# Loading the cached keys and values of a compressed-attention stage in chunks of 16 tokens instead of 8, with fewer and wider regrouping copies

## The chip, the cores and the metric

The kernel runs on one core of a Trainium2 chip, as one launch. The metric is the device time of that core in microseconds (us). One execution was also recorded by the hardware profiler; all rows shown below come from that one.

## The reference

A decoder trunk of four layers handles a prompt of 256 tokens and eight sample sequences of one token each. Layers 0 and 3 mix tokens with native sparse attention. It keeps, for every sample, 1024 past tokens in a paged cache (pages of 128 tokens, found through a page table), with four rows for each token: the raw key and value for compression, and the key and value for selection.

```
'cache_nsa_kv': (N_LAYERS_NSA, n_phys, PAGE_SIZE, 4, NSA_KV_HEADS, NSA_HEAD_DIM)   # 4 heads of 64, f32
past = kv_pages[page_table].reshape(b, past_len, 4, NSA_KV_HEADS, NSA_HEAD_DIM)
kv_all = jnp.concatenate([past, kv_cs.astype(past.dtype)], axis=1)
o_cmp, o_sel = _nsa_sparse(qg, q_pos, kv_all, cmp_pos, cmp_w1, cmp_w2, rel_bias)
```

For the compressed branch, windows of 32 tokens with a step of 16 go through a small network of two layers (`cmp_w1`, a GELU, `cmp_w2`). So each window is two neighbouring chunks of 16 tokens, and each sample has 64 chunks and 63 windows. The eight samples together give 8 pages x 8 samples x 256 KB = 16.8 MB of raw keys and values for each of the two layers.

## The kernel before

The kernel is written as a row of stages. In each stage every engine has its own program, and the stage ends when all of them have ended. The order of instructions is the order of the code, on each engine. SyncE (SP) issues nearly all transfers, all on one queue.

The stage that the change touches is `stage_nsa_compress`. It runs once in layer 0 and once in layer 3. It works through five groups `g`: groups 0 to 3 hold two samples each, that is 16 pages or 4.19 MB, and group 4 is the prompt. Each group has two rounds, one for keys (r = 0) and one for values (r = 1), so there are ten rounds `n`.

How a group is loaded (`chunk_pages`): one DMA for each page, into one of two buffers. Group 0 and 2 use the buffer `G[0]` in the arena, group 1 and 3 use `G[1]`, two free slots of the weight ring. Each buffer has two halves, one for each sample. In a half, a partition holds 8 tokens (half a chunk) of 512 floats, and page q of a sample lies on the partitions q, q + 8, q + 16, ..., 16 in all:

```
for b in range(2):
    ...
            page = cache_chunks[bass.ds(number + L * N_PHYS, 1), :, :, 0:2, :]
            fetched[g % 2].on(sp.dma_start(G[g % 2][b][q:128:PAGES],
```

The destination of one page's DMA is thus 16 partitions x 8 tokens x 512 floats. Group 0 is issued in the stage ahead, in `nsa_in_parts`, between the load of a piece of `cmp_w1` and eight copies of window rows from memory to memory; behind these comes the fifth and last unit of the input weights (`issue(sp, n0 + 5)`), which TensorE needs for the last third of its 128x512 matmuls (L1001). Group 1 is issued at the start of the stage. Groups 2 and 3 are issued when the transposes of the group that used the buffer are done (`pt_ready` at 16 and 32). The prompt's group is two DMAs of 16 neighbouring partitions x 8 tokens, issued at `pt_ready` 48. Behind it stand `key_pages(sp, l, 2)` and `key_pages(sp, l, 3)`: 16 pages each of selection keys, 128 KB a page onto 128 partitions, which only later stages read.

How a group is worked on: a step `i` is four transposes of 128x128 on TensorE (L1175) into one PSUM bank of four in turn. VectorE (L1248, the lower head of each pair) and ScalarE (L1260, the upper head) copy the bank's parts into `xt`, in the order in which the first-layer matmul reads its columns. As a partition holds half a chunk, the columns of a bank alternate between first and second halves of chunks; each engine makes four copies of 64x128 elements for a step. Two steps fill a pair of rows of `xt` (j and j + 4). So TensorE handles steps in pairs: four matmuls of 504 columns (L1222), then the eight transposes of the same pair of the next round. The first transpose of a group waits for the group's data (`fetched`), every matmul waits for the copies of its step (`pt_taken`, `pt_taken2`).

Of the kernel before, what the change touches and what calls it, by code (L numbers as in the profile page):

```python
# [17 lines left out]
ACT = mybir.ActivationFunctionType  # L18
# [4 lines left out]
SEQ = 256  # L23
# [11 lines left out]
PAGES = PAST // PAGE  # L35
N_PHYS = NB * PAGES * 5 // 4
HEADS = 16
KV = 4
# [123 lines left out]
def hybrid_trunk(nc, a, outs, consts, stop=None):  # L162
# [3 lines left out]
    with ctx:  # L166
# [707 lines left out]
        cache_pages = a["cache_nsa_kv"].rearrange("l g t r k d -> (l g) t r (k d)")  # L874
        cache_chunks = a["cache_nsa_kv"].rearrange("l g (c t) r k d -> (l g) c t r (k d)", t=CMP // 2)

# [42 lines left out]
        def compress_buffers(P):  # L919


            slots = [ring[:, (st["used"] + 2 + i) % SLOTS, :, :] for i in range(2)]
# [12 lines left out]

# [139 lines left out]
        def stage_nsa_compress(l):  # L1075
# [11 lines left out]
            rows = lambda g: 128 if g < 4 else SEQ // CMP  # L1087
            fc = [0, 256, 256, 512, 288]

# [20 lines left out]
            def regroup(i, h, t):  # L1110


                n, x = divmod(i, 8)
                jj, b = divmod(x, 2)
                R = rows(order[n][0])
                src = PS[64 * h:64 * h + 64, 4 + i % 4, t * 256:(t + 1) * 256]
                if R == 128:

                    src = src.rearrange("p (a c u q) -> p u a q c", a=2, c=8, u=2)
                    for u in range(2):  # L1120
                        dst = xt[64 * t:64 * t + 64, jj + 4 * u, :].rearrange("p (a k b q c) -> p a k b q c", a=2, k=2,
                                                                               b=2, c=8)
                        yield dst[:, :, h, b], src[:, u]
                else:
                    dst = xt[64 * t:64 * t + 64, jj + 4 * b, :].rearrange("p (a k n) -> p a k n", a=2, k=2)[:, :, h]
                    yield dst[:, :, 0:R], src.rearrange("p (a n) -> p a n", a=2)[:, :, 0:R]

            with nc.Block() as block:
                @block.sync
                def _(sp):  # L1130
                    loaded.on(sp.dma_start(w1[1], a["nsa_cmp_w1"][L, 1].rearrange("(j p) e -> p j e", p=128)), 16)
                    chunk_pages(sp, L, 1, G)

                    sp.wait_ge(stored.sem, stored.at(0))
                    near, bcmp = prompt_bias(p)
                    bias_near.on(sp.dma_start(near, bias_mats[:, :, 0:GRP, :]), 16)
                    bias_near.on(sp.dma_start(bcmp, bias_cmp), 16)
                    for g in (2, 3):
# [12 lines left out]
                @block.tensor  # L1151
                def _(pe):
# [7 lines left out]
                    def turn(n, j):  # L1160
# [9 lines left out]
                        part, t = G[g % 2][j % 2], 2 * (j // 2)  # L1170
                        for u in range(2):
# [36 lines left out]
                    for n, (g, r) in enumerate(order):  # L1208
                        for x in range(8):

                            j = x // 2 + 4 * (x % 2)
                            i = 8 * n + x + 1 - x % 2
                            pe.wait_ge(pt_taken.sem, pt_taken.at(i + 1))
                            pe.wait_ge(pt_taken2.sem, pt_taken2.at(i + 1))
                            for h in range(2):
                                if g < 4:
                                    cols = xt[:, j, :].rearrange("p (c n) -> p c n", n=64)[:, :, h:h + 63]
                                    o = PS[:, n % 2, 0:504]
                                else:
                                    cols = xt[:, j, :].rearrange("p (c n) -> p c n", n=128)[:, :, h:h + N_CMP_P]  # L1220
                                    o = PS[:, n % 2, 0:KV * N_CMP_P]
                                ins = nc.tensor.matmul(o, w1[r][:, 8 * h + j, :], cols, start=x == 0 and h == 0,  # L1222
                                                       stop=x == 7 and h == 1)
                            if x == 7:
# [4 lines left out]
                            if n == 0 and x == 5:  # L1229
                                pe.wait_ge(loaded.sem, loaded.at(16))  # L1230
                                position(1)
                            if x == 3 and n:
                                out(n - 1)
# [3 lines left out]
                def _(v):  # L1237
# [6 lines left out]
                    for i in range(8 * len(order)):  # L1244
                        v.wait_ge(pt_ready.sem, pt_ready.at(i + 1))
                        for t in range(2):
                            for dst, src in regroup(i, 0, t):
                                ins = nc.vector.tensor_copy(dst, src)  # L1248
                        pt_taken.on(ins)
                        if i == 12:  # L1250
                            position(1)

                @block.scalar
                def _(act):
                    def regroups(i0, i1):
                        for i in range(i0, min(i1, 8 * len(order))):
                            act.wait_ge(pt_ready.sem, pt_ready.at(i + 1))
                            for t in range(2):
                                for dst, src in regroup(i, 1, t):
                                    ins = nc.scalar.activation(dst, src, ACT.Copy)  # L1260
                            pt_taken2.on(ins)
# [1502 lines left out]
```

## Time and profile before

| | us |
|---|---|
| median of 3 runs | 3152.94 (3145.96 to 3159.91) |
| profiled execution, its own time | 3145.96 |
| profiled execution, span | 3144.2 |
| TensorE matmul busy | 2773.7 (88%) |
| VectorE busy | 852.0 (27%) |
| ScalarE busy | 619.1 (20%) |

The compress stage runs from about 242 to 417 us in layer 0 and from about 2467 to 2650 us in layer 3. In the tables, PE is TensorE (PEld its weight loads), DVE is VectorE, ACT is ScalarE, SPq is SyncE's queue. PEclk is the granted TensorE clock as a share of 2.4 GHz. DMA is the mean busy share of the core's 16 DMA engines, and it can come out a little over 1. A matmul of 32-bit floats shows as two instructions of TensorE.

### The profile page before, as it was taken

The page shows a single profiled execution, that of the slowest core. Times are in us where ns is not written, and L with a number is a line of the kernel's source. Part 1 is how long each engine was busy: PE and PEld are TensorE (multiplying, and loading weights), DVE is VectorE, ACT ScalarE, POOL GpSimd, SP SyncE. Part 2 cuts the span into 40 slices and gives each one's busy share as a digit, 9 for nine tenths or more (in the row PEclk, how much of TensorE's full clock was granted, in tenths as well). Part 3 has the DMA queues.
Part 4 walks back from the last instruction along what each step waited for, and adds up shares of the span by engine and source line. Part 5 has one row for each costly group of instructions (what it writes and reads, how often), then busy time and mean ns, then how long its engine had stood idle before and what let it go on. Part 6 is the DMA issues. An engine that isn't in the chain of part 4 may idle for free. (4 is left out here: it accounts for less than half of the span.)

```text
span 3144.2 us, 38069 instructions
## 1 busy us (share of the span) xinstructions
PE 2773.7 (88%) x15168; PEld 2076.4 (66%) x15168; DVE 852.0 (27%) x2016; ACT 619.1 (20%) x1816; POOL 0.2 (0%) x4
## 2 busy tenths in 40 slices
PE   5699999899999567899999856599999999988998
PEld 3546576578876465688878732478875656756887
DVE  1104434321010473210043258511000243542101
ACT  0114434210011211200032010210001243532100
POOL 0000000000000000000000000000000000000000
PEclk9799969999999785999999865799999897799999
DMA  6956420955643212366534205246557552055431
GB/s 216 355 158 154 112 76 27 312 187 206 232 161 134 80 34 81 122 233 227 195 121 156 83 0 174 80 161 241 214 214 204 125 128 88 1 178 198 157 137 41
DMA packets 287149, 472.05 MB, mean 150 GB/s; under 512 B 14940, under 2 KB 105005, under 8 KB 286390
## 3 DMA queue, kind: packets, MB, share of 16 engines
q1 hardware_dynamic: 277780, 461.55, 44.6%
q10 hardware_dynamic: 9216, 8.39, 0.8%
q8 instruction: 104, 1.70, 0.2%
q14 instruction: 49, 0.40, 0.0%
HBM read 448.86 MB, written 38.04 MB: 155 GB/s over the span
## 5 line engine op out<-in xcount | busy, mean ns | idle before, releaser
L747 PE MATMUL PS<-hT,ring 128*128 128x264 f32 x2048 | 467.0, 390 | 13.9 <-ACTq L782 13.9
L767 PE MATMUL PS<-arena,ring 128*128 128x264 f32 x2048 | 465.4, 387 | 4.9 <-DVE arena L817 4.9
L747 PEld LDWEIGHTS PS<-hT,ring 128*128 128x128 f32 x2048 | 390.4, 192 | 86.0 <-ACTq L782 15.6
L767 PEld LDWEIGHTS PS<-arena,ring 128*128 128x128 f32 x2048 | 387.3, 190 | 75.0 <-DVE arena L817 6.2
L1248 DVE COPY arena<-PS 64x128 f32<-64x128 f32 (+1 forms) x576 | 134.9, 268 | 184.3 <-PE PS L1175 179.4
L2275 PE MATMUL PS<-hT,ring 128*128 128x264 f32 x768 | 172.7, 386 | 2.9 <-DVE hT L652 2.9
L817 DVE TENSOR_TENSOR arena<-arena x128 | 55.4, 433 | 422.9 <-ACT arena L792 422.9
L1260 ACT ACTIVATE arena<-PS 64x128 f32<-64x128 f32 (+1 forms) x576 | 124.5, 259 | 199.4 <-PE PS L1175 195.2
L2275 PEld LDWEIGHTS PS<-hT,ring 128*128 128x128 f32 x768 | 145.1, 190 | 27.7 <-issue 3.2
L574 ACT ACTIVATE arena<-PS 128x264 f32<-128x264 f32 x64 | 25.0, 391 | 626.6 <-PE PS L767 490.8
L792 ACT ACTIVATE arena<-PS 128x264 f32 x128 | 50.1, 391 | 447.5 <-PE PS L747 447.5
L1222 PE MATMUL PS<-arena,hT 128*128 128x504 f32 (+1 forms) x320 | 128.8, 555 | 0.0
L1222 PE MATMUL PS<-arena,mT 128*128 128x504 f32 (+1 forms) x320 | 127.4, 544 | 0.0
L1001 PE MATMUL PS<-ring,hT 128*128 128x512 f32 (+1 forms) x288 | 125.3, 594 | 0.0
L1849 PE MATMUL PS<-hT,ring 128*128 128x264 f32 x384 | 91.7, 394 | 13.7 <-PEq L2187 10.1
L1001 PEld LDWEIGHTS PS<-ring,hT 128*128 128x128 f32 (+1 forms) x288 | 44.3, 156 | 79.7 <-issue 79.5
L2065 PE MATMUL PS<-arena 128*128 128x128 f32 x272 | 47.1, 354 | 52.7 <-DVEq L2006 52.7
L614 DVE TENSOR_SCALAR mT<-mT,coef_post 128x256 f32<-128x256 f32 x64 | 20.7, 351 | 266.7 <-ACT mT L575 266.6
L1849 PEld LDWEIGHTS PS<-hT,ring 128*128 128x128 f32 x384 | 74.5, 195 | 27.6 <-issue 14.5
L1909 PE MATMUL PS<-hT,ring 128*128 128x264 f32 x384 | 88.9, 396 | 2.9 <-DVE hT L652 2.9
L1222 PEld LDWEIGHTS PS<-arena,hT 128*128 128x128 f32 x320 | 59.4, 215 | 46.2 <-issue 45.0
L1222 PEld LDWEIGHTS PS<-arena,mT 128*128 128x128 f32 x320 | 56.7, 201 | 46.8 <-issue 45.8
(395 smaller groups left out, 3260.1 us busy)
## 6 DMA issues: line engine op xcount, KB each, us to landing
arena<-in_w_ada SPq DMA_DIRECT2D x36, 2048.0 KB, 12.5
ring<-in_w_mlp_in SPq DMA_DIRECT2D x32, 2048.0 KB, 8.3
ring<-in_w_mlp_out SPq DMA_DIRECT2D x32, 2048.0 KB, 7.9
ring<-in_w_ada SPq DMA_DIRECT2D x12, 2048.0 KB, 17.7
ring<-in_ssd_w_in SPq DMA_DIRECT2D x12, 2048.0 KB, 7.9
ring<-in_nsa_w_in SPq DMA_DIRECT2D x10, 2048.0 KB, 18.2
arena<-in_cache_nsa_kv SPq DMA_DIRECT2D x64, 256.0 KB, 7.3
ring<-in_cache_nsa_kv SPq DMA_DIRECT2D x64, 256.0 KB, 8.5
```

Source lines behind the costliest of these rows:

```text
L747: ins = nc.tensor.matmul(PS[:, m, 0:T], w[:, k, m * 128:(m + 1) * 128], hT[:, k, :], start=k == 0, stop=k == 7)
L767: ins = nc.tensor.matmul(PS[:, 4 + m, 0:T], w[:, k, m * 128:(m + 1) * 128], u[:, 8 * j + k, :], start=j == 0 and k == 0, stop=j == 3 and k ...
L792: mlp_taken.on(nc.scalar.activation(u[:, bass.ds(i * 16 + 4 * j + m, 1), :].rearrange("p a n -> p (a n)"), PS[:, m, 0:T], ACT.Relu), 1, 2)
L817: mlp_squared.on(nc.vector.tensor_tensor(w, w, w, ALU.mult), 1, 2)
L1001: ins = nc.tensor.matmul(PS[0:r, n % 4, :], hT[:, k, m * 128:m * 128 + r], w[:, k, :], start=k == 0, stop=k == 7)
L1222: ins = nc.tensor.matmul(o, w1[r][:, 8 * h + j, :], cols, start=x == 0 and h == 0, stop=x == 7 and h == 1)
L1248: ins = nc.vector.tensor_copy(dst, src)
L1260: ins = nc.scalar.activation(dst, src, ACT.Copy)
L1849: ins = nc.tensor.matmul(PS[:, 4 * h + m, 0:T], w[:, k, m * 128:(m + 1) * 128], src[:, 8 * d + k, :], start=d == 0 and k == 0, stop=d == d ...
L1909: ins = nc.tensor.matmul(PS[:, n % 4, 0:T], w[:, k, m * 128:(m + 1) * 128], hT[:, k, :], start=k == 0, stop=k == 7)
L2065: ins = nc.tensor.matmul(PS[:, w % 8, h * 128:(h + 1) * 128], kk[:, hh, s], qq[:, hh, t], start=True, stop=True)
L2275: ins = nc.tensor.matmul(PS[:, n % 4, 0:T], w[:, k, m * 128:(m + 1) * 128], hT[:, k, :], start=k == 0, stop=k == 7)
```

## The change

A partition now holds a whole chunk of 16 tokens, and the 128 partitions of a group hold both samples' 64 chunks. A page of 128 tokens is thus 8 chunks on 8 partitions, q, q + 16, q + 32 and so on, where q is the number of the page among the group's 16.

- Even groups go to one buffer of 2 x 8 x 512 floats a partition: one DMA a page, 8 partitions x 16 tokens. Odd groups go to two ring slots that do not lie side by side, so each page takes two DMAs of 8 partitions x 8 tokens.
- The regrouping copies are two of 64x256 elements a step and engine instead of four of 64x128. The prompt's group keeps two copies of 64x32.
- TensorE's order is two matmuls and four transposes in turn.
- The prompt's group is one DMA of 16 partitions x 16 tokens.
- `key_pages` 2 is issued right behind group 1, `key_pages` 3 right behind group 2.

```diff
-        cache_chunks = a["cache_nsa_kv"].rearrange("l g (c t) r k d -> (l g) c t r (k d)", t=CMP // 2)
+        cache_chunks = a["cache_nsa_kv"].rearrange("l g (c t) r k d -> (l g) c t r (k d)", t=CMP)
...
-            return [[P(CMP // 2, 2 * KV * HD) for _ in range(2)], slots]
+            return [P(2, CMP // 2, 2 * KV * HD), [ring[:, (st["used"] + 2 + i) % SLOTS, :, :] for i in range(2)]]
...
-            for b in range(2):
-                for n in range(0, PAGES, 4):
-                    numbers = page_numbers(sp, [(2 * g + b) * PAGES + q for q in range(n, n + 4)])
-                    for q, number in zip(range(n, n + 4), numbers):
-                        page = cache_chunks[bass.ds(number + L * N_PHYS, 1), :, :, 0:2, :]
-                        fetched[g % 2].on(sp.dma_start(G[g % 2][b][q:128:PAGES],
-                                                       page.rearrange("g c t r n -> (g c) t (r n)")), 16)
+            for n in range(0, 2 * PAGES, 4):
+                numbers = page_numbers(sp, [2 * g * PAGES + q for q in range(n, n + 4)])
+                for q, number in zip(range(n, n + 4), numbers):
+                    page = cache_chunks[bass.ds(number + L * N_PHYS, 1), :, :, 0:2, :]
+                    if g % 2 == 0:
+                        page = page.rearrange("g c t r n -> (g c) t (r n)")
+                        dst = G[0][q:128:2 * PAGES].rearrange("p u t n -> p (u t) n")
+                        fetched[0].on(sp.dma_start(dst, page), 16)
+                    else:
+                        page = page.rearrange("g c (u t) r n -> (g c) u t (r n)", u=2)
+                        for u in range(2):
+                            fetched[1].on(sp.dma_start(G[1][u][q:128:2 * PAGES], page[:, u]), 16)
...
-                if R == 128:
-
-                    src = src.rearrange("p (a c u q) -> p u a q c", a=2, c=8, u=2)
-                    for u in range(2):
-                        dst = xt[64 * t:64 * t + 64, jj + 4 * u, :].rearrange("p (a k b q c) -> p a k b q c", a=2, k=2,
-                                                                               b=2, c=8)
-                        yield dst[:, :, h, b], src[:, u]
+                dst = xt[64 * t:64 * t + 64, j, :].rearrange("p (a k n) -> p a k n", a=2, k=2)[:, :, h]
+                if R == 128:
+                    return (dst.rearrange("p a (q c) -> p a q c", c=8), src.rearrange("p a (c q) -> p a q c", c=8))
+                return dst[:, :, 0:R], src[:, :, 0:R]
...
                     chunk_pages(sp, L, 1, G)
+                    key_pages(sp, l, 2)
...
                         chunk_pages(sp, L, g, G)
+                        if g == 2:
+                            key_pages(sp, l, 3)
...
-                    for b in range(2):
-                        o = b * CMP // 2
-                        fetched[0].on(sp.dma_start(G[0][b][0:SEQ // CMP], src[:, o:o + CMP // 2]), 16)
-                    key_pages(sp, l, 2)
-                    key_pages(sp, l, 3)
+                    fetched[0].on(sp.dma_start(G[0][0:SEQ // CMP].rearrange("p u t n -> p (u t) n"), src), 16)
...
-                        for x in range(8):
-
-                            j = x // 2 + 4 * (x % 2)
-                            i = 8 * n + x + 1 - x % 2
+                        for j in range(8):
+                            i = 8 * n + j
                             pe.wait_ge(pt_taken.sem, pt_taken.at(i + 1))
...
-                            if x % 2 and n + 1 < len(order):
-                                turn(n + 1, x - 1)
-                                turn(n + 1, x)
+                            if n + 1 < len(order):
+                                turn(n + 1, j)
```

SyncE, layer 0, before: the end of group 1 (into `ring`), the bias loads and the start of group 2 (into `arena`). ISA rows compute a page's address.

```order
L933 ISA
L933 DMA ring<-in_cache_nsa_kv 16x8x512
L1136 DMA arena<-bias_matrices 128x2x512
L1137 DMA arena<-bias_matrices 128x480
L905 TENSOR_LOAD page_no
L933 ISA
L933 DMA arena<-in_cache_nsa_kv 16x8x512
```

SyncE, layer 0, in the changed kernel: the end of group 1 (L938) and the start of `key_pages` 2 (L917).

```order
L938 ISA
L938 DMA ring<-in_cache_nsa_kv 8x8x512
L905 TENSOR_LOAD page_no
L917 ISA
L917 DMA ring<-in_cache_nsa_kv 128x256
```

And in the changed kernel the end of these 16 pages, the bias loads and the start of group 2 (L934):

```order
L917 ISA
L917 DMA ring<-in_cache_nsa_kv 128x256
L1135 DMA arena<-bias_matrices 128x2x512
L1136 DMA arena<-bias_matrices 128x480
L905 TENSOR_LOAD page_no
L934 ISA
L934 DMA arena<-in_cache_nsa_kv 8x16x512
```

A page of an even group is one DMA of 8 partitions instead of 16, a page of an odd group two (32 DMAs a group instead of 16), and 16 DMAs of selection keys now stand between groups 1 and 2 on the one queue; 16 more stand between groups 2 and 3.

TensorE, layer 0, before: the first round of the stage. L1156 is the position term, L1175 the transposes, L1222 the matmuls.

```order
L1156 MATMUL PS<-par,mT 128x1 x16
L1175 MATMUL PS<-wide,arena 128x128 x32
L1222 MATMUL PS<-arena,mT 128x504 x4
L1175 MATMUL PS<-wide,arena 128x128 x8
L1222 MATMUL PS<-arena,mT 128x504 x4
```

TensorE, the same place in the changed kernel (L1172 the transposes, L1217 the matmuls).

```order
L1153 MATMUL PS<-par,mT 128x1 x16
L1172 MATMUL PS<-wide,arena 128x128 x32
L1217 MATMUL PS<-arena,mT 128x504 x2
L1172 MATMUL PS<-wide,arena 128x128 x4
L1217 MATMUL PS<-arena,mT 128x504 x2
```

The number and shapes of TensorE's instructions are the same, in turns half as long.

## Rows read from the trace of the kernel before

**Rows 1.** The page: engines; costliest groups (line, shapes, count, busy, mean ns, idle before).
```profile
PE 2773.7 (88%) x15168; PEld 2076.4 (66%) x15168; DVE 852.0 (27%) x2016; ACT 619.1 (20%) x1816; POOL 0.2 (0%) x4
...
L1248 DVE COPY arena<-PS 64x128 f32<-64x128 f32 (+1 forms) x576 | 134.9, 268 | 184.3 <-PE PS L1175 179.4
```
**Rows 2.** Busy time in stretches: us, busy us, PEclk, DMA share, GB/s; rounds 3 to 6, both layers.
```profile
312.21:347.87 35.66, 35.66 (x152) 20.06 (x151) 14.98 (x63) 15.95 (x67) 0.00 (x0) 1.00 0.58 118
...
2540.21:2575.87 35.66, 35.66 (x152) 20.05 (x151) 15.00 (x63) 15.95 (x67) 0.00 (x0) 1.00 0.59 119
```
**Rows 3.** TensorE's waits, stage of layer 0: who for whom, us, times, longest.
```profile
PE PS L1199 <- ACT arena L1274: 0.4, 1, 0.4
PE PS L1175 <- DVE arena L1248: 0.4, 1, 0.4
```
**Rows 4.** Timeline of SyncE's queue, layer 0, then layer 3 (start, us, line, count).
```profile
144.68 12.99 SPq L933 DMA_DIRECT2D arena<-in_cache_nsa_kv  x16
...
244.19 12.62 SPq L933 DMA_DIRECT2D ring<-in_cache_nsa_kv  x16
256.86 0.58 SPq L1136 DMA_DIRECT2D arena<-bias_matrices  x1
...
276.13 12.84 SPq L933 DMA_DIRECT2D arena<-in_cache_nsa_kv  x16
312.21 12.81 SPq L933 DMA_DIRECT2D ring<-in_cache_nsa_kv  x16
...
2370.14 12.63 SPq L933 DMA_DIRECT2D arena<-in_cache_nsa_kv  x16
```
**Rows 5.** Busy time in stretches, as rows 2: the transfer of group 1 in both layers.
```profile
250.00:265.00 15.00, 14.65 (x66) 9.56 (x65) 11.42 (x48) 10.51 (x48) 0.00 (x0) 0.93 1.07 207
...
270.00:275.00 5.00, 5.00 (x24) 3.09 (x24) 1.03 (x5) 0.00 (x0) 0.00 (x0) 1.00 0.12 41
...
2495.00:2500.00 5.00, 5.00 (x14) 3.29 (x14) 1.03 (x5) 0.00 (x0) 0.00 (x0) 0.50 0.18 64
```
**Rows 6.** The same, layer 0: the prompt's two DMAs, then the selection keys.
```profile
350.50:353.80 3.30, 3.30 (x15) 1.97 (x14) 1.92 (x8) 1.75 (x8) 0.00 (x0) 1.00 1.10 108
...
355.00:369.00 14.00, 14.00 (x60) 7.67 (x58) 5.77 (x24) 6.32 (x26) 0.00 (x0) 1.00 0.79 246
```
**Rows 7.** Timeline of TensorE: first transposes of groups 1, 2 (layer 0), 1 (layer 3).
```profile
277.58 1.43 PE L1222 MATMUL PS<-arena,hT 128*128 128x504 f32 x3
278.85 0.60 PE L1175 MATMUL PS<-wide,ring 128*128 128x128 f32 x4
...
314.93 0.82 PE L1175 MATMUL PS<-wide,arena 128*128 128x128 f32 x6
...
2506.85 1.04 PE L1175 MATMUL PS<-wide,ring 128*128 128x128 f32 x8
```
**Rows 8.** The stage ahead: TensorE's timeline from L1001 on, then DMA stretches, both layers.
```profile
171.81 62.65 PE L1001 MATMUL PS<-ring,hT 128*128 128x512 f32 x144
...
2394.50 62.65 PE L1001 MATMUL PS<-ring,hT 128*128 128x512 f32 x144
...
166.00:175.00 9.00, 9.00 (x35) 6.46 (x34) 1.36 (x8) 1.54 (x4) 0.00 (x0) 1.00 1.08 396
...
196.00:235.00 39.00, 39.00 (x95) 13.70 (x93) 0.00 (x0) 3.48 (x6) 0.00 (x0) 1.00 0.01 2
...
2422.00:2436.00 14.00, 14.00 (x33) 4.23 (x32) 0.00 (x0) 1.20 (x2) 0.00 (x0) 1.00 0.01 4
```
**Rows 9.** TensorE after a wait of 9.14 us: timeline, then stretches.
```profile
2014.47 15.76 PE L1849 MATMUL PS<-arena,ring 128*128 128x264 f32 x57 [9.14 <-PEq L2611]
...
2018.00:2020.00 2.00, 2.00 (x6) 1.49 (x6) 0.00 (x0) 0.00 (x0) 0.00 (x0) 0.50 0.00 0
2020.00:2022.00 2.00, 2.00 (x10) 1.72 (x9) 0.00 (x0) 0.00 (x0) 0.00 (x0) 0.95 0.00 0
```
**Rows 10.** Copies of VectorE by shape, prompt's rounds and sample rounds (mean ns).
```profile
L1248 DVE COPY arena<-PS 64x32 f32<-64x32 f32 x20 | 3.7, 183 | 8.1 <-PE PS L1175 7.8
...
L1248 DVE COPY arena<-PS 64x128 f32<-64x128 f32 x208 | 50.0, 278 | 67.3 <-PE PS L1175 65.8
```
**Rows 11.** TensorE in layer 0: 16-row transposes between 504-column and 60-column matmuls.
```profile
396.70 3.65 PE L1222 MATMUL PS<-arena,hT 128*128 128x504 f32 x8
...
400.28 0.67 PE L1175 MATMUL PS<-wide,arena 16*128 16x16 f32 x8
400.88 1.10 PE L1222 MATMUL PS<-arena,mT 128*128 128x60 f32 x8
```

More of the change, by code:

```diff
@@ L919, in compress_buffers @@
         def compress_buffers(P):
-            slots = [ring[:, (st["used"] + 2 + i) % SLOTS, :, :] for i in range(2)]
-            return [[P(CMP // 2, 2 * KV * HD) for _ in range(2)], slots]
+            return [P(2, CMP // 2, 2 * KV * HD), [ring[:, (st["used"] + 2 + i) % SLOTS, :, :] for i in range(2)]]
         def chunk_pages(sp, L, g, G):
-            for b in range(2):
-                for n in range(0, PAGES, 4):
-                    numbers = page_numbers(sp, [(2 * g + b) * PAGES + q for q in range(n, n + 4)])
-                    for q, number in zip(range(n, n + 4), numbers):
-                        page = cache_chunks[bass.ds(number + L * N_PHYS, 1), :, :, 0:2, :]
-                        fetched[g % 2].on(sp.dma_start(G[g % 2][b][q:128:PAGES],
-                                                       page.rearrange("g c t r n -> (g c) t (r n)")), 16)
+            for n in range(0, 2 * PAGES, 4):
[10 more added lines that the diff above has]
+                            fetched[1].on(sp.dma_start(G[1][u][q:128:2 * PAGES], page[:, u]), 16)
         def nsa_places():
@@ L1087, in stage_nsa_compress @@
             rows = lambda g: 128 if g < 4 else SEQ // CMP
-            fc = [0, 256, 256, 512, 288]
+            fc = [0, 512, 256, 1024, 272]
             def compressed(act, n):
@@ L1110, in regroup @@
             def regroup(i, h, t):
[L1113 to L1114 removed]
+                n, j = divmod(i, 8)
                 R = rows(order[n][0])
[L1116 removed]
+                src = PS[64 * h:64 * h + 64, 4 + i % 4, t * 256:(t + 1) * 256].rearrange("p (a n) -> p a n", a=2)
+                dst = xt[64 * t:64 * t + 64, j, :].rearrange("p (a k n) -> p a k n", a=2, k=2)[:, :, h]
                 if R == 128:
[L1119 to L1126 removed]
+                    return (dst.rearrange("p a (q c) -> p a q c", c=8), src.rearrange("p a (c q) -> p a q c", c=8))
+                return dst[:, :, 0:R], src[:, :, 0:R]
             with nc.Block() as block:
@@ L1169, in turn @@
                             pe.wait_ge(pt_taken2.sem, pt_taken2.at(i - 3))
-                        part, t = G[g % 2][j % 2], 2 * (j // 2)
+                        part, t = G[1][2 * j // 8] if g % 2 else G[0][:, 2 * j // 8], 2 * j % 8
                         for u in range(2):
@@ L1216, in _ @@
                                 if g < 4:
-                                    cols = xt[:, j, :].rearrange("p (c n) -> p c n", n=64)[:, :, h:h + 63]
+                                    x = xt[:, j, :].rearrange("p (c n) -> p c n", n=64)[:, :, h:h + 63]
                                     o = PS[:, n % 2, 0:504]
                                 else:
-                                    cols = xt[:, j, :].rearrange("p (c n) -> p c n", n=128)[:, :, h:h + N_CMP_P]
+                                    x = xt[:, j, :].rearrange("p (c n) -> p c n", n=128)[:, :, h:h + N_CMP_P]
                                     o = PS[:, n % 2, 0:KV * N_CMP_P]
-                                ins = nc.tensor.matmul(o, w1[r][:, 8 * h + j, :], cols, start=x == 0 and h == 0,
-                                                       stop=x == 7 and h == 1)
-                            if x == 7:
+                                ins = nc.tensor.matmul(o, w1[r][:, 8 * h + j, :], x, start=j == 0 and h == 0,
+                                                       stop=j == 7 and h == 1)
+                            if j == 7:
                                 mm_ready.on(ins)
-                            if x % 2 and n + 1 < len(order):
-                                turn(n + 1, x - 1)
-                                turn(n + 1, x)
-                            if n == 0 and x == 5:
+                            if n + 1 < len(order):
+                                turn(n + 1, j)
+                            if n == 0 and j == 5:
                                 pe.wait_ge(loaded.sem, loaded.at(16))
                                 position(1)
-                            if x == 3 and n:
+                            if j == 3 and n:
                                 out(n - 1)
@@ L1246, in _ @@
                         for t in range(2):
-                            for dst, src in regroup(i, 0, t):
-                                ins = nc.vector.tensor_copy(dst, src)
+                            ins = nc.vector.tensor_copy(*regroup(i, 0, t))
                         pt_taken.on(ins)
@@ L1258, in regroups @@
                             for t in range(2):
-                                for dst, src in regroup(i, 1, t):
-                                    ins = nc.scalar.activation(dst, src, ACT.Copy)
+                                dst, src = regroup(i, 1, t)
+                                ins = nc.scalar.activation(dst, src, ACT.Copy)
                             pt_taken2.on(ins)
```

## The prediction

> **What bounds the kernel now.** I read the page first [rows 1]: TensorE is busy 88% of the span, and the copies that the change halves are 134.9 us of VectorE, an engine at 27%. The 184.3 us that VectorE idles ahead of them is idled behind TensorE's transposes. Next the stage itself, by stretches [rows 2]: over rounds 3 to 6 TensorE is busy 35.66 of 35.66 us at full clock in both layers, while VectorE has 15.0 and ScalarE 15.9. So a group of two rounds costs TensorE 35.7 us. Then TensorE's waits in the stage [rows 3]: 0.4 us for a copy and 0.4 us for the GELU, and none for a DMA. The stage is bound by TensorE, and what the change takes from VectorE and ScalarE is not on the path. So the question is whether the data still comes in time, which the queue's timeline and the DMA stretches answer [rows 4 to 7].
>
> **How the data comes in before.** The 16 DMAs of a group are 4.19 MB (16 x 262,144 bytes). They are issued in 12.6 us [rows 4] but move at 207 GB/s with the DMA engines full (share 1.07), so a group takes 20.3 us [rows 5]. The queue runs dry at 270.6 (0.12 of the 5 us from 270 on, over 1.07). Behind group 1 lie only the two bias loads, 0.77 MB (128 x 1504 floats), some 2.5 us at the rate of the selection keys, 246 GB/s at a share of 0.79, so 311 when full [rows 6]. Group 1 is thus moved from 247.8 to 268.1, and the first transpose that needs it is at 278.85 [rows 7]: 10 us to spare. Groups 2 and 3 are issued 36 us apart and take 20.3: 16 us to spare.
>
> **What the new shape does to that rate.** The rows have two rates for DMAs of 16 partitions x 8 tokens with runs of 2 KB. Pages on partitions 8 apart go at 207 GB/s. The prompt's, on 16 neighbouring partitions, go at 108 GB/s with the engines as full (1.10) [rows 6]. So it isn't the bytes or the runs that set the rate, it is which partitions are written. The selection keys, on all 128 partitions, have shorter runs and are faster. The new DMAs write 8 partitions, 16 apart, and the trace has none such. Bounds: at best the rate stays at 207. From 16 to 8 of the same spread of partitions, at 12.9 GB/s for each, it is 103. At worst each partition gets what the prompt's get, 108 / 16 = 6.75, and eight get 54. I take 103.5, half of 207; the prompt's 108 lies right beside it. A group then takes 40.5 us, more than the 35.7 that TensorE needs for it. The bound of the stage changes from TensorE to the DMAs.
>
> The Trainium skill speaks for this step and against the change. Its page "SBUF — State Buffer", section "Door 1: The DMA port swizzle", says that bits 2 to 4 and bit 6 of the partition's number choose one of 16 ports, at most 27.2 GB/s each. By that rule partitions 8 apart reach 8 ports (218 GB/s), the prompt's 16 reach 4 (109), and eight partitions 16 apart reach 4 as well (109, or 38.5 us a group). The trace agrees for the first two with 207 and 108. The page "DMA: Bandwidth & Descriptors", section on why a DMA increments its semaphore by 16, says that a DMA runs on as many engines as divide the slowest dimension, at most 16: that would be 8 engines, so the DMA share would read about half while the queue is full. No row here shows that.
>
> **The stage of layer 0, with 103.5 GB/s.** The new code issues everything of a group on one queue in order, so the transfers form a chain. Group 1 starts at 247.8 as before and ends at 288.3. Its 32 DMAs cost the queue at most 32 x 0.79 = 25 us of issue (12.62 / 16 for one [rows 4]), which is less than the 40.5 of moving. The 16 selection pages behind it (2.1 MB) take 6.7 us at 311 GB/s and the bias loads 2.5. Group 2, whose buffer was free at 276.1 [rows 4], starts at 297.5 and ends at 338.0. Sixteen more selection pages end at 344.7, and group 3 ends at 385.2; add 1 us until TensorE sees it. In these 137.4 us TensorE waits three times: it wants group 1 at 278.9 and gets it at 289 (10 us), wants group 2 two rounds later at 325 to 328 and gets it at 339 (11 to 14), wants group 3 at 375 to 378 and gets it at 386 (8 to 11). The waits are in series with its work, but only the last arrival counts. Before, that point was 314.93 + 35.66 = 350.6 [rows 7, 2]. Layer 0 is later by 35.6 us.
>
> The layer 3 stage has the same chain from 2473.0 (dry at 2495.8, less 2.5, less 20.3 [rows 5]). It ends at 2610.4, with 1 us 2611.4. Before: 2506.85 + 36.08 + 35.66 = 2578.6, where 36.08 is the distance of the first transposes of groups 1 and 2 in layer 0 [rows 7]. Later by 32.8 us. Both layers: 68.4 us.
>
> **The clock after a wait.** After an idle 9.14 us TensorE worked at 0.50 of its clock (1.2 of 2.4 GHz) from 2014.5 to about 2020.2, then at full [rows 9]. Some 5.7 us at half speed lose 2.9. Behind the first two waits this is taken from the next wait. Behind the last it stays: 3 us a layer, 6 in all.
>
> **Group 0, in the stage ahead.** It takes 40.5 us instead of 20.3 as well. Before, it was issued from 144.7 and the queue was dry at 196, after window copies and the last 2 MB of input weights, which TensorE takes up at two thirds of L1001, 171.8 + 41.8 = 213.6. With 20.2 us more it would be 216: 3 us late. In layer 3 it was dry at 2422, so 2442 against 2394.5 + 41.8 = 2436.3: 6 us late [rows 8]. But these copies also ran at 396 GB/s for a while, above their mean, and if the engines that have less to do leave the others more of the memory, nothing is late. Between 0 and 9 I take 5.
>
> **What is removed.** A copy of 64x128 takes 278 ns and one of 64x32 183 [rows 10], so 64x256 takes an estimated 278 + 128 x 0.99 = 405. VectorE's step falls from 4 x 278 = 1112 ns to 810, ScalarE's likewise. TensorE's work for a step is 35.66 / 16 = 2.23 us and hides either. What shows is the start, where eight steps of transposes come with no matmul between: TensorE's 0.4 us of wait [rows 3] goes and the last bank comes 0.3 us earlier, so 1 us in both layers. The moved `key_pages` are done before their readers now as before; nothing waited for them, so nothing is gained.
>
> **TensorE's shorter turns.** Between 504-column matmuls and full transposes I cost the switch at nothing, since TensorE is busy in all of 35.66 us with a switch at every pair of steps [rows 2]. With 16-row transposes it isn't free. The eight instructions of four matmuls take 8 x 0.423 = 3.38 us (three from 277.58 to 278.85 [rows 7]), but from 396.70 to the transposes at 400.28 it is 3.58 [rows 11]. So the switch costs 0.2, and four more of them in two rounds cost 1 to 2 us a layer. At the most 3, at the least 0; I take 2 for both. It falls behind group 3's arrival, so it counts.
>
> **The sum.** 68.4 + 6 + 5 - 1 + 2 = 80 us. Against the profiled execution: 3146 + 80 = 3226. That execution is the fastest of three, 7 us below their median of 3153; with the median, 3233.
>
> **Rivals.**
> - *The rate stays near 207.* At the 396 GB/s of the window copies [rows 8] each of 16 engines carries 25 GB/s, so even one engine for each of the eight partitions would carry near 200, if the partitions written don't limit them. Group 1 then ends at 269, nothing waits, and the stage stays TensorE's: 3146 - 1 + 2, about 3147 (3154 by the median). For it: the trace has no DMA on such partitions. Against: both measured rates fall with the spread of the partitions at engines that read as full.
> - *Faster: the copies are on the path after all.* If fewer copies let TensorE's order run tighter, the stage would gain in each of its 160 steps. It decides only if TensorE waits for copies, and that is 0.4 us a layer [rows 3]; at most it gives the start's 1 us and, with the DMAs as fast as before, 1 us more in each layer's first bank. About 3143. Against: VectorE is busy 42% of rounds 3 to 6 [rows 2].
> - *Partition by partition.* Eight partitions at 6.75 GB/s are 54 GB/s and 78 us a group. The chain is 249 us instead of 137, so each layer loses some 112 more, and group 0 ends the input weights some 35 us late in each: 3146 + 80 + 224 + 70 = 3520. For it: the prompt's rows. Against: pages 8 apart had twice that for each partition.
>
> **How the numbers follow.** Chances: 0.87 for the half rate, 0.07 for no change of rate, 0.02 for faster, 0.04 for the slow case. Inside the likeliest case the rate may be 95 to 118 GB/s: a group 44.2 to 35.5 us, the chain 149 to 122, so 23 us more or 31 less over both layers. With group 0 at 0 to 9 and the turns at 0 to 3 the sum is 43 to 108, and the time by the median 3196 to 3261. That range holds nearly all of the likeliest case, and with it 8 in 10. Half a per cent is 16 us, about what a measurement of this kernel can tell from no change. Faster by more: 0.01; within it 0.08; slower 0.91.
>
> **What would show it.** In the profile of the changed kernel: (1) the stretches of groups 1 to 3 at 100 to 110 GB/s, about 40 us each; (2) TensorE waiting for a DMA into `ring` and `arena` at its transposes, three times a layer, 8 to 14 us each and some 30 to 35 in all; (3) clock 0.50 for some 6 us after each; (4) VectorE's copies near 405 ns, half as many; (5) the stage 35 to 40 us longer. If (1) shows 200 GB/s, the whole of it is wrong. If (1) holds and (2) doesn't, the chain is mistimed.

## The result and the profile after

| | kernel before | changed kernel |
|---|---|---|
| median of 4 runs, us | 3156.4 (3146.0 to 3164.7) | 3246.2 (3240.9 to 3253.8) |
| ratio | | 1.0288, 95% interval 1.0248 to 1.0328 |
| execution of the profile, us | 3146.0 | 3272.7 |

The changed kernel is slower by 90 us; forecast were 80 (3233, range 3196 to 3261). Its profiled execution lies 26 us above the median of its timed runs, and the one of the kernel before 10 below its own; what that is stands under e1 and e8.

The page of the changed kernel, engines and the two groups of copies:

```profile
PE 2814.9 (86%) x15168; PEld 2095.5 (64%) x15168; DVE 835.8 (26%) x1760; ACT 604.4 (18%) x1560; POOL 0.2 (0%) x4
...
L1241 DVE COPY arena<-PS 64x256 f32<-64x256 f32 (+1 forms) x320 | 118.5, 370 | 303.9 <-PE PS L1172 301.3
...
L1253 ACT ACTIVATE arena<-PS 64x256 f32<-64x256 f32 (+1 forms) x320 | 109.7, 343 | 315.0 <-PE PS L1172 312.3
```

The copies did get cheaper (118.5 us of VectorE against 134.9 [rows 1]), and the time ahead of them in which VectorE idles behind TensorE's transposes rose from 184.3 to 303.9 us. The next view, TensorE's waits over the whole run, says what TensorE itself stood for. Before, TensorE waited for no DMA in this stage [rows 3]:

```profile
PE PS L1172 <- DMA ring<-in_cache_nsa_kv: 55.3, 4, 15.5
...
PE PS L1172 <- DMA arena<-in_cache_nsa_kv: 27.1, 2, 14.3
...
PE PS L1005 <- DMA ring<-in_nsa_w_in: 5.4, 2, 3.3
```

Six waits for a group's data, three a layer, 82.4 us in all, and 5.4 us for the last unit of input weights. In order of time, layer 0 (TensorE's timeline, the lines with a wait in brackets):

```profile
296.70 1.12 PE L1172 MATMUL PS<-wide,ring 128*128 128x128 f32 x4 [15.55 <-DMA ring<-in_cache_nsa_kv]
349.19 1.11 PE L1172 MATMUL PS<-wide,arena 128*128 128x128 f32 x4 [14.32 <-DMA arena<-in_cache_nsa_kv]
402.18 1.12 PE L1172 MATMUL PS<-wide,ring 128*128 128x128 f32 x4 [13.78 <-DMA ring<-in_cache_nsa_kv]
403.09 3.45 PE L1217 MATMUL PS<-arena,hT 128*128 128x504 f32 x4
```

Groups arrive 52.5 and 53.0 us apart, where TensorE needs 35.7 for one [rows 2]. Behind the last wait four matmul instructions take 3.45 us, against 1.86 at full clock: TensorE resumed at 1.2 of its 2.4 GHz (granted clock 0.50 from 402.2 to 406.2). The same time by stretches (us, busy us, PEclk, DMA share, GB/s):

```profile
255.00:275.00 20.00, 20.00 (x97) 13.32 (x96) 8.99 (x23) 8.04 (x22) 0.00 (x0) 0.93 0.54 103
275.00:296.70 21.70, 6.16 (x19) 2.73 (x17) 1.67 (x4) 3.48 (x6) 0.00 (x0) 0.66 0.67 134
...
303.00:330.00 27.00, 27.00 (x120) 14.99 (x119) 10.00 (x24) 10.78 (x27) 0.00 (x0) 1.00 0.54 106
...
355.00:385.00 30.00, 30.00 (x130) 16.58 (x129) 10.79 (x26) 11.48 (x29) 0.00 (x0) 1.00 0.53 103
```

While chunks alone are moved the rate is 103 to 106 GB/s, half the 207 of [rows 5], and the DMA share is 0.54 instead of 1.07. SyncE's queue in the same layer:

```profile
246.79 29.81 SPq L938 DMA_DIRECT2D ring<-in_cache_nsa_kv  x32
277.68 19.52 SPq L917 DMA_DIRECT2D ring<-in_cache_nsa_kv  x16
...
298.72 27.71 SPq L934 DMA_DIRECT2D arena<-in_cache_nsa_kv  x16
```

Group 2 is issued only at 298.7, 22.6 us later than before, because the issue of what stands ahead of it takes longer. Group 1 takes 29.8 us for 32 DMAs, where 16 took 12.6 before. That is the number of DMAs: in e4, where the data moves faster, the same 32 take 31.6. The keys behind it take 19.5 us for 16 pages, where 32 took 19.6 to 19.8 before, and the 16 DMAs of group 2 take 27.7 instead of 12.8. In e4 these two take 9.3 and 16.9, so here an issue takes longer while the transfers ahead of it are slow.

### The profile page after: what moved, and what is told of

Same layout as the page of the kernel before. It is cut to its first block and busy times, and to the rows that moved or that the text cites. A ratio compares the mean times of both kernels' runs of the same rounds, so it can differ in the third digit from the quotient of the medians.

```text
span 3270.9 us, 37747 instructions
## 1 busy us (share of the span) xinstructions
PE 2814.9 (86%) x15168; PEld 2095.5 (64%) x15168; DVE 835.8 (26%) x1760; ACT 604.4 (18%) x1560; POOL 0.2 (0%) x4
## 5 line engine op out<-in xcount | busy, mean ns | idle before, releaser
L747 PEld LDWEIGHTS PS<-hT,ring 128*128 128x128 f32 x2048 | 390.5, 192 | 85.9 <-ACTq L782 15.6
L1241 DVE COPY arena<-PS 64x256 f32<-64x256 f32 (+1 forms) x320 | 118.5, 370 | 303.9 <-PE PS L1172 301.3
L1253 ACT ACTIVATE arena<-PS 64x256 f32<-64x256 f32 (+1 forms) x320 | 109.7, 343 | 315.0 <-PE PS L1172 312.3
L2268 PEld LDWEIGHTS PS<-hT,ring 128*128 128x128 f32 x768 | 145.1, 190 | 27.7 <-issue 3.3
L1217 PE MATMUL PS<-arena,hT 128*128 128x504 f32 (+1 forms) x320 | 145.4, 594 | 0.0
L1217 PE MATMUL PS<-arena,mT 128*128 128x504 f32 (+1 forms) x320 | 137.9, 558 | 0.0
L1172 PEld LDWEIGHTS PS<-wide,arena 128*128 128x128 f32 (+1 forms) x384 | 49.3, 161 | 67.9 <-issue 29.7
L1172 PEld LDWEIGHTS PS<-wide,ring 128*128 128x128 f32 x256 | 33.6, 148 | 91.2 <-DMA ring<-in_cache_nsa_kv 58.6
```

The source lines that it names most:

```text
L747: ins = nc.tensor.matmul(PS[:, m, 0:T], w[:, k, m * 128:(m + 1) * 128], hT[:, k, :], start=k == 0, stop=k == 7)
L1172: ins = nc.tensor.transpose(PS[:, 4 + i % 4, o:o + R], part[0:R, t + u, c:c + 128], ident[0:R, 0:R])
L1217: ins = nc.tensor.matmul(o, w1[r][:, 8 * h + j, :], x, start=j == 0 and h == 0, stop=j == 7 and h == 1)
L1241: ins = nc.vector.tensor_copy(*regroup(i, 0, t))
L2268: ins = nc.tensor.matmul(PS[:, n % 4, 0:T], w[:, k, m * 128:(m + 1) * 128], hT[:, k, :], start=k == 0, stop=k == 7)
```

## The experiments

Two things were to be told apart: what sets the rate of the new loads, and where the stage's further time comes from. Ratios are to the kernel before, run on the same chip at the same time.

**e1: the changed kernel once more.** No edit.

> The changed kernel once more, as the mark for the three beside it, and to see how much of its time is a matter of one execution. In its first profile layer 0's prompt stage, whose code is not touched, took 134.5 us at a granted clock of 0.65, where the kernel before had 116.7 at 0.79. Theory L (that stage falls by chance on one of two courses of the clock): the time lies again at 3241 to 3254 us, and the new profile has 116 to 123 or 134 us there, unconnected with the change. Theory M (the later stage start or the new order makes it slow each time): 134 us again in layer 0. Both expect three waits of 12 to 16 us for a DMA in each layer at the transposes.

3250.4 us, ratio 1.0325 (1.0290 to 1.0361). Six waits again, 71.3 us in all, 7.6 to 15.5 each, four of them below the 12 to 16 expected. The stage takes 222.7 us in layer 0 and 227.6 in layer 3, 47.3 and 44.0 longer than in the first profile of the kernel before: 91.3 in sum, as much as the timed runs lost. The prompt stage of layer 0 now took 123.1 us (SyncE's queue, 466.05 to 589.16) where the first profile has 134.1, so that slow course isn't the changed kernel's own. Theory L.

**e8: the kernel before once more**, one execution. No edit.

> The kernel before once more, for its profile. Theory L (the clock falls on one of several courses in each execution, whatever the kernel): the untouched prompt stages take 116 to 135 us and the last rounds of the compress stage 7.3 to 11.7 us, other values than in its first profile. Theory M (these courses belong to a kernel): 116.7 and 122.9 us, and 7.3 and 11.3, again.

3165.4 us. Its prompt stage in layer 0, by SyncE's first and last DMAs of it and by its stretch:

```profile
418.14 0.46 SPq L1336 DMA_DIRECT2D mT<-const_narrow  x1
...
549.30 4.97 SPq L917 DMA_DIRECT2D arena<-in_cache_nsa_kv  x8
```

```profile
418.10:549.30 131.20, 122.49 (x581) 93.28 (x581) 56.52 (x127) 57.66 (x209) 0.00 (x0) 0.67 0.14 46
```

131.2 us at a granted clock of 0.67, where the same code in the first profile took 116.2 (418.2 to 534.5, clock 0.79). VectorE is busy 56.5 us in either. So two executions of the unchanged kernel differ by 15 us in this one stage, and by the clock that TensorE is granted in it. The first profile of the kernel before had the short course, the one of the changed kernel the long one. That is 18 us of the 127 between the two profiled executions; the timed runs, 90 us apart, are the measure.

**e4: a page's 8 partitions 4 apart instead of 16.** Number, shape and bytes of the DMAs stay. The odd groups (`G[1]`) are placed likewise (not shown).

```diff
-                        dst = G[0][q:128:2 * PAGES].rearrange("p u t n -> p (u t) n")
+                        dst = G[0][32 * (q // 4) + q % 4:32 * (q // 4) + 32:4].rearrange("p u t n -> p (u t) n")
...
-                    return (dst.rearrange("p a (q c) -> p a q c", c=8), src.rearrange("p a (c q) -> p a q c", c=8))
+                    return (dst.rearrange("p a (s q c) -> p a s q c", s=4, c=8),
+                            src.rearrange("p a (s c q) -> p a s q c", s=4, c=8))
```

> The changed kernel, but the 8 partitions of a page are 4 apart instead of 16 (page q on 32*(q//4) + q%4 + 4c); number, shape and bytes of the DMAs stay, and the copies read the columns in another order, as many copies of as many elements. Theory P (the spread of the written partitions sets the rate): a page now reaches as many different groups of four partitions as a page of the kernel before, the rate is 180 to 207 GB/s, a group takes 20 to 23 us, TensorE never waits for group data, and the time is that of the kernel before, 3150 to 3160 us. Theory E (8 partitions are served by half the DMA engines, which then are the limit): 103 to 108 GB/s and 3246 us as in the changed kernel. Theory Q (each partition takes at most 12.9 GB/s): the same 103 GB/s and 3246 us.

3163.1 us, ratio 1.0037 (1.0011 to 1.0063), 87 us below e1 on the same chip: nearly all of the loss is gone with the place of the partitions alone. TensorE's waits for groups in the whole run, and the DMAs in stretches of group 0, group 2 and group 3:

```profile
PE PS L1173 <- DMA arena<-in_cache_nsa_kv: 1.9, 2, 1.2
```

```profile
145.00:161.00 16.00, 16.00 (x73) 13.68 (x72) 0.00 (x0) 3.08 (x8) 0.00 (x0) 1.00 0.51 175
...
290.00:302.00 12.00, 12.00 (x46) 6.46 (x45) 5.00 (x12) 5.23 (x13) 0.00 (x0) 1.00 0.53 186
...
325.00:350.00 25.00, 25.00 (x107) 13.90 (x106) 9.26 (x23) 9.70 (x25) 0.00 (x0) 1.00 0.40 126
```

82.4 us of waits have become 1.9, and in the even groups 8 partitions take 175 to 186 GB/s, so up to 23 GB/s each. Theories E and Q fall: the DMA share is 0.51 to 0.53 here as in the changed kernel's 0.54, and half the engines carry 186 GB/s when the partitions let them. By the Trainium skill ("DMA: Bandwidth & Descriptors", "Why a DMA increments its semaphore by 16 and not by 1") eight partitions are served by eight of the sixteen engines, and the share of one half agrees. By its page "SBUF — State Buffer", "Door 1: The DMA port swizzle", partitions 4 apart reach eight ports and 16 apart four; 186 against 103 GB/s agrees with that.

The odd groups don't reach that rate. Group 3 moves at 126 GB/s at a DMA share of 0.40, since the queue needs 31.6 us to issue its 32 DMAs (4.19 MB in 31.6 us are 133 GB/s). So even with well placed partitions two DMAs a page bring an odd group close to TensorE's 35.7 us: 31.6 of issue, where it took 12.6 before.

**e6: the 8 partitions side by side**, in the odd groups too; the regrouping copies read the columns in their plain order.

```diff
-                        dst = G[0][q:128:2 * PAGES].rearrange("p u t n -> p (u t) n")
+                        dst = G[0][8 * q:8 * q + 8].rearrange("p u t n -> p (u t) n")
```

> The changed kernel, but a page's 8 partitions lie side by side (page q on 8q to 8q+7). DMAs, bytes and the number of copies stay. Theory P (the spread of the written partitions sets the rate; partitions of one group of four share a limit near 26 GB/s): a page reaches two groups of four at a time, 52 to 54 GB/s, a group takes 78 to 80 us, the last group arrives some 100 us later than in the changed kernel in each layer, the input weights some 35 us later, and the time is near 3500 us; between 3250 and 3500 if DMA engines that work on different pages spread the load. Theory E or Q (8 engines, or 12.9 GB/s a partition): 103 GB/s and 3250 us, as with partitions 16 apart.

3361.5 us (two runs), ratio 1.0656 (1.0611 to 1.0701). The waits for groups over the run and for input weights, and stretches of the DMAs in groups 1, 2 and 3:

```profile
PE PS L1172 <- DMA ring<-in_cache_nsa_kv: 99.1, 4, 40.8
PE PS L1172 <- DMA arena<-in_cache_nsa_kv: 53.6, 2, 28.7
PE PS L1005 <- DMA ring<-in_nsa_w_in: 43.5, 2, 22.8
```

```profile
290.00:320.00 30.00, 8.68 (x44) 5.45 (x43) 2.57 (x7) 3.48 (x6) 0.00 (x0) 0.69 0.57 73
...
360.00:380.00 20.00, 18.74 (x82) 10.10 (x80) 6.68 (x16) 7.62 (x19) 0.00 (x0) 1.00 0.54 71
...
410.00:440.00 30.00, 30.00 (x130) 16.66 (x129) 10.73 (x26) 11.49 (x29) 0.00 (x0) 0.99 0.54 108
```

Slower again, by some 104 us by the two ratios, as e1 ran on another chip. For the first two groups the order of the theory holds: 4 apart 186, 16 apart 103, side by side 71 to 73 GB/s. The size doesn't: expected were 52 to 54. And group 3, placed just like them, moves at 108, no slower than with partitions 16 apart; its last wait in layer 0 is 10.4 us, after 40.8 and 28.7. By the Trainium skill's page "SBUF — State Buffer", section "Door 1: The DMA port swizzle", one such page of the cache reaches two ports; at its 27.2 GB/s for each, 54 is the estimate. The stretches shown are a third above that in the first two groups and twice that in the third. The expectation named DMA engines that work on different pages and so spread the load, for a time between 3250 and 3500; that would explain it, but no run separates it.

**e2: the selection keys back at the end of the stage.**

```diff
                     chunk_pages(sp, L, 1, G)
-                    key_pages(sp, l, 2)
...
-                        if g == 2:
-                            key_pages(sp, l, 3)
...
                     fetched[0].on(sp.dma_start(G[0][0:SEQ // CMP].rearrange("p u t n -> p (u t) n"), src), 16)
+                    key_pages(sp, l, 2)
+                    key_pages(sp, l, 3)
```

> The changed kernel with the 32 loads of selection keys back at the end of the stage, behind the prompt's group; the loads of chunks stay as changed. Theory A (the two sets of 16 keys stretch the chain of groups by what the profile shows, 52.5 us from arrival to arrival against 40 for a group at 105 GB/s, about 12 us a set): the arrivals are 40 to 42 us apart, and 2 x 2 x 12 = 48 us are gained, 3198 us. Theory B (a set costs the 6.7 us of the prediction and the rest is the groups' own): arrivals 46 us apart, 27 us gained, 3219 us. Theory C (the keys ride on idle DMA engines): no gain, 3246 us. All expect waits of TensorE for group data to stay in part, as 40 is more than 35.7.

3206.7 us, ratio 1.0170 (1.0129 to 1.0211): 44 us less than e1 on the same chip. Arrivals in layer 0 and, below, a stretch of group 3's end:

```profile
289.80 1.12 PE L1171 MATMUL PS<-wide,ring 128*128 128x128 f32 x4 [10.84 <-DMA ring<-in_cache_nsa_kv]
330.60 0.65 PE L1171 MATMUL PS<-wide,arena 128*128 128x128 f32 x4 [2.06 <-DMA arena<-in_cache_nsa_kv]
376.87 1.12 PE L1171 MATMUL PS<-wide,ring 128*128 128x128 f32 x4 [9.95 <-DMA ring<-in_cache_nsa_kv]
```

```profile
370.00:377.00 7.00, 0.13 (x1) 0.13 (x2) 0.00 (x0) 0.00 (x0) 0.00 (x0) 0.50 1.09 91
```

The first two arrivals are 40.8 us apart, a group at 103 GB/s (in layer 3 they are 42.9 and 41.0 apart). The third of layer 0 takes longer, since group 3 is issued only when its buffer is free, and the keys behind it then run beside its end. With both in flight all DMA engines read as busy (1.09), at 91 GB/s. Theory A, nearly to its 48 us: the moved keys cost about half of the whole loss.

**e3: both sets of keys at the stage's start**, ahead of group 1 (the same calls, moved to the first line of the stage's transfers).

> The changed kernel with both sets of selection keys issued at the start of the stage, ahead of group 1, so that no load of chunks is in flight beside them. Theory A1 (keys and chunks slow each other where they are in flight together): the two sets alone take 6 to 7 us each, groups then arrive 40 to 42 us apart, the last group arrives some 11 us earlier than in the changed kernel, 22 us gained over both layers, 3224 us. Theory A2 (a set costs about 12 us wherever it stands in the queue): 24 us are only moved ahead, the last arrival stays, 3246 us.

3247.7 us, as e1. Group 1 now arrives 67.1 us after the stage's start, behind a wait of 32.6 us, instead of 49.9, so two sets cost 17.2, or 8.6 each, with no chunks beside them. The later arrivals are 42 to 43 us apart, but for the last of layer 0, which TensorE doesn't wait for. Group 3's first transposes start 148.9 and 152.3 us after the stage's start, against 146.3 and 151.2 in e1: no earlier. So nothing was gained, as A2 says, though a set costs 8.6 us here and not its 12. And the price is issue, not moving: 32 loads of keys take the queue 20.0 us to issue, and group 1 is issued 20.3 us later than in e1, while the DMA engines read as 0.66 busy in the 10 us before. In a queue that is the bound, loads ahead of the last group cost time at the start as well as in the middle.

**e5: the kernel before, with only the keys moved.** The two calls behind groups 1 and 2, none at the end.

> The kernel before, with the one edit that the selection keys are issued behind groups 1 and 2 as in the changed kernel; its loads of chunks, copies and order stay. Theory A (the moved keys cost time only because a group at half the rate already takes longer than TensorE's two rounds): a group and a set of keys together take 20.3 and 7 to 12 us, less than 35.7, so nothing waits and the time is that of the kernel before, 3150 to 3165 us. Theory B (moved keys hold up group data by themselves): waits for a DMA at the transposes and 10 to 20 us more.

3157.4 us, ratio 1.0010 (0.9991 to 1.0028), and no wait for a DMA at the transposes. So the same move costs nothing that shows where a group takes 20 us, and 44 us where it takes 40.

**e7, e9, e10: TensorE's turns in pairs**, on e4's kernel; e9 is e4's kernel again, e10 e7's.

```diff
-                            if n + 1 < len(order):
-                                turn(n + 1, j)
+                            if j % 2 and n + 1 < len(order):
+                                turn(n + 1, j - 1)
+                                turn(n + 1, j)
```

> The kernel of e4 (a page's partitions 4 apart, which took 3163 us and has no long wait) with TensorE's turns in pairs again, four matmuls and then eight transposes. What of the 3 to 10 us a layer by which e4's stage is longer than before is the shorter turns? In e4's profile rounds 7 and 8 take 18.5 and 13.3 us against 18.0 and 12.2 to 12.7. Theory T (turns beside 16-row transposes cost 0.2 us each): rounds 7 and 8 take 18.0 and 12.2 to 12.7 us, 2 to 3 us less over both layers, 3160 us. Theory C (the rest is the point at which the clock falls near the end of the stage, which is not tied to the turns): round 9 takes 7.3, 8.6, 11.3 or 11.7 us with either order. Both can hold.

> The kernel of e4 again (partitions 4 apart, turns of two matmuls and four transposes), beside e7's kernel on one chip. e4 took 1.0037 of the kernel before and e7, which differs only in its turns, 0.9988: 15 us, while rounds 7 and 8 in the profiles account for 1.6 us a layer. Theory S (only the 3 us of the rounds are the turns', the rest was the scatter of the executions by the clock): the two kernels lie 2 to 6 us apart. Theory R (shorter turns cost more than the rounds show, by an earlier fall of the clock): again 12 to 16 us apart, and e4's kernel has the last rounds at 11.7 us in both layers where the other has 7 to 11.

> The kernel of e7 again, for the comparison named at e9. Theory S: 0.998 to 1.001 of the kernel before and 2 to 6 us below e9. Theory R: 12 to 16 us below e9. Neither expects it to be faster than the kernel before by more than 0.3%, since TensorE's rounds keep their 17.8 us.

In pairs 3149.2 and 3151.5 us, ratios 0.9988 (0.9971 to 1.0006) and 0.9993 (0.9975 to 1.0012). In single turns 3160.3 in e9, 1.0027 (1.0009 to 1.0045). On one chip they are 9 us apart, 14 in the earlier calls: neither S (2 to 6) nor R (12 to 16) cleanly. Theory T of e7, 2 to 3 us for the turns and 3160 us, was too small too. TensorE's timeline, e9 first (four of 16-row transposes in a turn), then e7 (eight):

```profile
401.25 1.96 PE L1218 MATMUL PS<-arena,hT 128*128 128x504 f32 x4
403.13 0.42 PE L1173 MATMUL PS<-wide,arena 16*128 16x16 f32 x4
403.48 1.96 PE L1218 MATMUL PS<-arena,hT 128*128 128x504 f32 x4
```

```profile
389.21 3.65 PE L1218 MATMUL PS<-arena,hT 128*128 128x504 f32 x8
392.79 0.66 PE L1173 MATMUL PS<-wide,arena 16*128 16x16 f32 x8
```

Four matmul instructions and four transposes come every 2.23 us (401.25 to 403.48). Eight and eight took 4.17 (389.21 to 392.79, and 0.59 more to the next). So each extra switch beside 16-row transposes costs 0.3 us at most, and there are eight of them in a layer, four in each of two rounds: some 2 us. The whole stage takes 184.3 to 186.3 us in the four cases with single turns (e4 and e9, both layers) and 180.4 to 183.7 in the four with pairs (e7 and e10); the kernel before has 175.4 and 176.1 in layer 0, 183.6 twice in layer 3. The first two means are 3.2 us apart: 6.4 us in both layers, of the 9 to 14. Some 2.4 of the 6.4 are not the turns but waits for group data, which are 1.9 us in e4 and 6.2 in e9, against 2.0 in e7 and 1.4 in e10. The 4.0 left are about what the extra switches account for, 2 us a layer. Where the rest of the 9 to 14 is stays open; it is within what the clock scatters.

## Why the prediction was right, and where it missed

The bound changes from TensorE to the transfers, as forecast, and e4 shows that the place of the partitions does it. The steps in the prediction's order:

- *The rate.* Taken at 103.5 GB/s by halving 207, measured 103 to 106. The number hit, but the reason given with it, 12.9 GB/s for each partition, isn't borne out: e4 writes as few partitions at up to 186, 23 for each, so as far as it rests on that reason the hit is luck. The worst bound, each partition at 6.75, falls with it. What e4 shows is that the place of the partitions written is what counts; e6's first two groups fit that, and its third, at 108, isn't explained.
- *The chain of layer 0 and 3.* Missed in size. Forecast were 137.4 us from the start of group 1, which put the last arrival 35.6 and 32.8 us later than before, 68.4 in sum. Measured from the stage's start the last arrival is later by 49.0 and 42.4 us in the first profile, 38.1 and 39.6 in e1: 78 to 91 in sum. The term at fault is the selection keys, sized at 6.7 us a set from 311 GB/s, a rate stretched from 246 to what it might be with the DMA engines full. By the 246 of rows 6 as they stand, a set takes 8.5 us, and alone it took 8.6 (e3). By e2 the moved keys cost 44 us, 11 for each of four sets. From group to group they and the bias loads added 6 to 12 (arrivals 46.9 to 53.0 us apart against 40.8). Group 1, which has no keys ahead of it, already came 3 to 5 us late: 49.9 to 51.7 us after the stage's start, forecast 46.6, and 47.0 and 49.0 in e2. Two things weren't in the sum: the slow issue, by which the keys reach the DMA engines late, and the low rate where keys and chunks run together (91 GB/s in e2). How much is due to either was not separated.
- *The issue.* Missed, without harm: the 32 DMAs of an odd group were to cost the queue at most 25 us of issue. They took 29.0 to 31.8 in the changed kernel and 31.6 in e4. It hides behind the 40 us of moving here, and shows in e4.
- *The waits.* Forecast 8 to 14 us each and 30 to 35 a layer; measured 12.3 to 15.6 each in the first profile, 41.2 a layer on average, and 7.6 to 15.5 in e1.
- *The clock after a wait.* Forecast 3 us behind the last one. At 402.2 TensorE is at half clock for some 4 us, so 2.
- *Group 0.* Forecast 5 us in both layers: waits of 5.4 us in the first profile and 1.4 in e1.
- *Shorter turns.* Missed in size: forecast 2 us in both layers, found some 4 by the stages without their waits and 9 to 14 by the time (e7, e9, e10). The forecast's 0.2 us a switch would itself give 3.2 for eight more switches a layer; the switch measured nearer 0.3.
- *The stage.* Forecast 35 to 40 us longer; it is 58.4 and 46.9 longer in the first profile, 47.3 and 44.0 in e1.
- *The copies.* 405 ns were forecast for 64x256; by shape the changed kernel has 417. What they free shows nowhere in the time, and e4 and e7, which have the cheap copies and no long waits, aren't faster than before.

The rivals: unchanged rate is refuted by the rate of 103 to 106. Faster is refuted for the changed kernel by its time. What the cheaper copies are worth by themselves is bounded by e7 and e10: with the rate and the turns out of the way, what is left of the change gives 0.9988 and 0.9993, both with 1 in their interval, so some 9 us at most. The 3 us of that rival are below what these runs can tell. The slow case of 54 GB/s didn't come.

The sum was 80 and the loss 90. They lie that close in part because misses offset each other: the arrivals were too small by 9 to 23 us and the turns by at least 2; the clock was 2 too large and group 0 up to 4. Measured in e1, and with 4 us for the turns, the terms add up to 78 + 4 + 4 + 1 = 87 us. In the first profile they make 91 + 4 + 4 + 5 = 104, near the 109 that are left of its 127 without the 18 of the prompt stage. The two differ by less than runs of the kernel before scatter (3139.3 to 3167.0).

## What to carry to other kernels

When a layout puts each load on fewer partitions, work out the rate of the load first, from rows with the same kind of destination, and compare the time of a group with the compute time of a group; only if the load is still the shorter is anything gained by cheaper copies. Spacing the few partitions well (4 apart here, not 16 and not 1) gives nearly the whole rate back. Then count the DMAs too: two for each page made the issue of a group, 31.6 us, its new limit. Don't put transfers that nobody waits for ahead of ones that are the bound: the same move cost nothing that shows before and about 44 us after.

## What the hardware showed beside

- Eight partitions with runs of 2 KB take 186 GB/s when 4 apart and 103 when 16 apart. Side by side they take 71 to 73 in the first two groups of layer 0 and 108 in the last.
- DMA share is no measure of how near the transfers are to their bound: 0.54 was the full queue in the changed kernel, and 1.09 went with 91 GB/s where chunk loads and keys ran together.
- Issue slows when the transfers ahead are slow: the same 16 loads of keys took 9.3 to 11.7 us to issue in e4 and 18.1 to 21.7 in the changed kernel.
- A DMA of 8 partitions x 8 tokens costs the queue 0.99 us of issue in e4 (31.6 / 32), one of 16 partitions x 8 tokens 0.79 before: half the bytes cost more.
- The untouched prompt stage of layer 0 takes 116 to 134 us, with TensorE's granted clock between 0.79 and 0.65, in executions of either kernel.
